# Expert table of the second half built from keys, look-ups and transposes spread over the dots, shares collected five dots later

## The edit

The second half's table is built from the key numbers as the search has them (one column for each pick, partitions by head and token) with codes in that layout, ahead of the spreading of the expert numbers. Its one-hots in the tile layout, which the look-ups need, are built and transposed later, four tiles at a time, behind dots 13 to 16; all of those transposes use one PSUM bank. The late look-ups move from dots 2, 3, 4, 14, 15, 16, 17 to dots 2, 4, 6, 17, 18, 19, 20, and the placing of blocks 1 and 2 from dots 4 and 17 to dots 6 and 20. The shares of a tile are spread and collected five dots behind its dot instead of two. Some code numbers are computed ahead of the search.

```diff
--- before.py
+++ after.py
@@ -79,7 +79,10 @@
 
 SHARE_BANKS = [3, 1]
 GATE_BANKS = [2, 1]
-LATE_LOOKS = {n: n - 1 for n in range(2, GROUP + 1)} | {n: n - 10 for n in range(14, 14 + GROUP)}
+LATE_LOOKS = {2 * g: g for g in range(1, GROUP)} | {13 + g: g for g in range(GROUP, 2 * GROUP)}
+LATE_TURNS = {9 + g: g for g in range(GROUP, 2 * GROUP)}
+COLLECT = 5
+PLACE_AT = {b: min(n for n in LATE_LOOKS if (LATE_LOOKS[n] + 1) * GROUP >= end) for b, (_, end) in enumerate(BLOCKS) if b}
 
 OUT_ORDER = list(range(HEADS, KD)) + list(range(HEADS))
 
@@ -164,6 +167,8 @@
         key_count = sb("key_count", [P, NKEYS], BF16)
         ident16 = sb("ident16", [P, P], BF16)
         idx_v = sb("idx_v", [P, TILES], U32)
+        pick_code = sb("pick_code", [P, TOPK])
+        pick_bits = sb("pick_bits", [P, 2, TOPK], U32)
         token_gates = sb("token_gates", [P, TILES, 2])
         psum = ctx.enter_context(nc.psum_tensor("psum", [P, 8, QC], F32))
         bank = [psum[:, i, :] for i in range(8)]
@@ -338,6 +343,8 @@
                 ns, base = slice(half * PAIRS, (half + 1) * PAIRS), CODE0 + half * CODE_HALF
                 G.iota(own_code[:, ns], [[CODE_STEP, PAIRS]], base=base, channel_multiplier=1, allow_small_or_imprecise_dtypes=True)
                 ins = G.iota(tile_code[:, ns], [[CODE_STEP >> 7, PAIRS]], base=base >> 7, channel_multiplier=0, allow_small_or_imprecise_dtypes=True)
+            G.iota(pick_bits[:, 0, :], [[0, TOPK]], base=0, channel_multiplier=1)
+            ins = G.iota(pick_bits[:, 1, :], [[1, TOPK]], base=CODE0 + CODE_HALF, channel_multiplier=0)
             ins.then_inc(S["codes_set"], 1)
 
 
@@ -466,11 +473,14 @@
             root(S_X2, "x2_mean", "x2_root")
             act.wait_ge(S["xn_ready"], 1)
 
-            def keep_turned(half):
-
-                for g in range(half * GROUP, (half + 1) * GROUP):
-                    act.wait_ge(S["turned_mm"], g + 1)
-                    A(turned_i[:, GROUP * g:GROUP * (g + 1), :].rearrange("p g n -> p (g n)"), bank[(7, 2)[g % 2]], ACT.Copy).then_inc(S["turned_out"], 1)
+            def keep_turned(g):
+
+                act.wait_ge(S["turned_mm"], g + 1)
+                A(turned_i[:, GROUP * g:GROUP * (g + 1), :].rearrange("p g n -> p (g n)"), bank[(7, 2)[g % 2] if g < GROUP else 0],
+                  ACT.Copy).then_inc(S["turned_out"], 1)
+
+            def keep_table(half):
+
                 act.wait_ge(S["table_mm"], half + 1)
                 A((table, table1)[half], bank[5 + half][:, 0:NKEYS], ACT.Copy).then_inc(S["table_out"], 1)
 
@@ -482,10 +492,12 @@
                 act.wait_ge(S["sc_ready"], half + 1)
                 A(sc[:, :, :].rearrange("p a n -> p (a n)"), bank[3][:, 2 * P:4 * P], ACT.Copy).then_inc(S["sc_out"], 1)
                 if half:
-                    keep_turned(0)
+                    for g in range(GROUP):
+                        keep_turned(g)
+                    keep_table(0)
                 act.wait_ge(S["top_sub"], half + 1)
                 A(gate[:, :], gate[:, :], ACT.Exp, accum_out=gsum[:, 0:1]).then_inc(S["gate_exp"], 1)
-            keep_turned(1)
+            keep_table(1)
 
 
             for n in range(TILES):
@@ -494,6 +506,8 @@
                 A(dot_act[:, n:n + 1], dot[:, 1, n:n + 1], ACT.Gelu_apprx_tanh, bias=dot[:, 0, n:n + 1]).then_inc(S["acts"], 1)
                 act.wait_ge(S["acts"], n + 1)
                 A(coef[:, n % 2, :], token_gates[:, n, :], ACT.Copy, scale=dot_act[:, n:n + 1]).then_inc(S["coef_set"], 1)
+                if n + COLLECT - 2 in LATE_TURNS:
+                    keep_turned(LATE_TURNS[n + COLLECT - 2])
                 act.wait_ge(S["coef_set"], n + 1)
                 act.wait_ge(S["tiles_hot"], 1 + [a <= n < b for a, b in BLOCKS].index(True))
                 if n >= 2:
@@ -693,21 +707,39 @@
                 step(V.tensor_reduce(key[:, :, :], hot, AX.X, ALU.add))
                 step(V.scalar_tensor_tensor(expert[:, :], key[:, 0, :], float(NKEYS), key[:, 1, :], ALU.mult, ALU.add))
 
-            def one_hots(half):
+            def split_experts(half):
 
                 V.tensor_scalar(eij[:, 0, :], idx[:, half, :], 7, None, ALU.logical_shift_right)
                 step(V.tensor_scalar(eij[:, 1, :], idx[:, half, :], NKEYS - 1, None, ALU.bitwise_and))
                 step(V.tensor_copy(eijf[:, half, :, :], eij[:, :, :]))
-                if half:
-                    dve.wait_ge(S["table_mm"], half)
-                    dve.wait_ge(S["turned_mm"], half * GROUP)
+
+            def tile_hots():
+
                 own = own_bits[:, 0, :].bitcast(F32)
                 for m in range(PAIRS):
-                    n = half * PAIRS + m
-                    V.tensor_scalar(hot_i[:, m, :], key_count[:, :], eijf[:, half, 0, m:m + 1], None, ALU.is_equal)
-                    ins = V.tensor_scalar(hot_j[:, m, :], key_count[:, :], eijf[:, half, 1, m:m + 1], own[:, n:n + 1], ALU.is_equal, ALU.mult)
+                    V.tensor_scalar(hot_i[:, m, :], key_count[:, :], eijf[:, 0, 0, m:m + 1], None, ALU.is_equal)
+                    ins = V.tensor_scalar(hot_j[:, m, :], key_count[:, :], eijf[:, 0, 1, m:m + 1], own[:, m:m + 1], ALU.is_equal, ALU.mult)
                     if m % GROUP == GROUP - 1:
                         ins.then_inc(S["hot_ready"], 1)
+
+            def pick_hots():
+
+                own = pick_bits[:, 1, :].bitcast(F32)
+                dve.wait_ge(S["table_mm"], 1)
+                dve.wait_ge(S["turned_mm"], GROUP)
+                for m in range(TOPK):
+                    V.tensor_scalar(hot_i[:, m, :], key_count[:, :], key[:, 0, m:m + 1], None, ALU.is_equal)
+                    ins = V.tensor_scalar(hot_j[:, m, :], key_count[:, :], key[:, 1, m:m + 1], own[:, m:m + 1], ALU.is_equal, ALU.mult)
+                    if m % GROUP == GROUP - 1:
+                        ins.then_inc(S["hot_ready"], 1)
+
+            def late_hots(g):
+
+                if g == GROUP:
+                    dve.wait_ge(S["table_mm"], HALVES)
+                for m in range((g - GROUP) * GROUP, (g - GROUP + 1) * GROUP):
+                    ins = V.tensor_scalar(hot_i[:, m, :], key_count[:, :], eijf[:, 1, 0, m:m + 1], None, ALU.is_equal)
+                ins.then_inc(S["hot_ready"], 1)
 
             def look(g):
 
@@ -743,6 +775,12 @@
             V.tensor_copy(ident16[:, :], ident)
             step(V.tensor_copy(own_bits[:, 1, :], own_code[:, :]))
             step(V.tensor_scalar(own_bits[:, 0, :], own_bits[:, 1, :], 16, None, ALU.logical_shift_left))
+            step(V.tensor_copy(pick_code[:, :], pick_bits[:, 1, :]))
+            for mask, shift, scale in ((T - 2, 1, CODE_STEP), (1, 0, P // 2), (P - T, 5, TOPK)):
+                step(V.tensor_scalar(pick_bits[:, 1, :], pick_bits[:, 0, :], mask, shift, ALU.bitwise_and, ALU.logical_shift_right))
+                step(V.scalar_tensor_tensor(pick_code[:, :], pick_bits[:, 1, :], float(scale), pick_code[:, :], ALU.mult, ALU.add))
+            step(V.tensor_copy(pick_bits[:, 0, :], pick_code[:, :]))
+            step(V.tensor_scalar(pick_bits[:, 1, :], pick_bits[:, 0, :], 16, None, ALU.logical_shift_left))
 
             def row_dots(n):
 
@@ -773,10 +811,14 @@
                 expert_of_pairs()
 
                 V.tensor_tensor(picks[:, 0], repeat(expert[:, :], 2 * HH), over(pattern("head_of"), TOPK), ALU.mult).then_inc(S["picks_ready"], 1)
+                if half:
+                    pick_hots()
                 dve.wait_ge(S["picks_mm"], half + 1)
                 V.tensor_copy(idx[:, half, :], bank[0][:, 0:PAIRS]).then_inc(S["idx_ready"], 1)
-                dve.wait_ge(S["idx_ready"], half + 1)
-                one_hots(half)
+                if half == 0:
+                    dve.wait_ge(S["idx_ready"], 1)
+                    split_experts(0)
+                    tile_hots()
                 dve.wait_ge(S["gate_exp"], half + 1)
                 step(V.reciprocal(gsum[:, 1:2], gsum[:, 0:1]))
                 step(V.tensor_scalar(gate[:, :], gate[:, :], gsum[:, 1:2], None, ALU.mult))
@@ -805,19 +847,25 @@
 
             for n in range(1, TILES):
                 row_dots(n)
-                if n >= 2:
-                    collect(n - 2)
+                if n >= COLLECT:
+                    collect(n - COLLECT)
+                if n == min(LATE_TURNS) - 1:
+                    dve.wait_ge(S["idx_ready"], HALVES)
+                    split_experts(1)
+                if n in LATE_TURNS:
+                    late_hots(LATE_TURNS[n])
                 if n in LATE_LOOKS:
                     look(LATE_LOOKS[n])
-                if n == GROUP:
-                    place_block(1)
-                if n == max(LATE_LOOKS):
-                    place_block(2)
-                mark_places(n - 1)
-
-            mark_places(TILES - 1)
-            collect(TILES - 2)
-            collect(TILES - 1)
+                for b in (1, 2):
+                    if n == PLACE_AT[b]:
+                        place_block(b)
+                if n >= COLLECT - 1:
```

(42 more changed lines are left out.)

## The computation

```python
def reference(x, ..., peer_w_q, peer_subkeys, peer_u, peer_v):
    for l in range(DEPTH):
        h = rmsnorm(x, norm_mix_g[l])
        proj = h @ w_in[l]
        ...
        x = x + jnp.concatenate([out_a, out_b], axis=-1) @ w_out[l]
        x = x + peer_ffn(rmsnorm(x, norm_ffn_g[l]), peer_w_q[l], peer_subkeys[l], peer_u[l], peer_v[l])
    return x

def retrieve(xblk):      # inside peer_ffn: 8 heads, 128 keys a side, 16 experts a head, rows of 2048
    t = xblk.shape[0]
    q = (xblk @ w_q).reshape(t, PEER_HEADS, 2, PEER_D_HALF)
    s = jnp.einsum('thpd,hpnd->thpn', q, subkeys).astype(jnp.float32)
    sv, si = lax.top_k(s, PEER_TOPK)
    cand = (sv[:, :, 0, :, None] + sv[:, :, 1, None, :]).reshape(t, PEER_HEADS, PEER_TOPK * PEER_TOPK)
    cand_id = (si[:, :, 0, :, None] * PEER_N_KEYS + si[:, :, 1, None, :]).reshape(t, PEER_HEADS, PEER_TOPK * PEER_TOPK)
    top_s, top_pos = lax.top_k(cand, PEER_TOPK)
    experts = jnp.take_along_axis(cand_id, top_pos, axis=-1)
    g = jax.nn.softmax(top_s, axis=-1).astype(xblk.dtype)
    u = u_tab[experts]
    a = jax.nn.gelu(jnp.einsum('thkd,td->thk', u, xblk))
    vv = v_tab[experts]
    return jnp.einsum('thk,thkd->td', g * a, vv)
```

## Baseline

| what | value |
|---|---|
| median of 3 runs | 407.01 us (406.59 to 407.06) |
| the profiled execution's own time | 408.6 us |
| its span, slowest core (core 1) | 406.8 us |
| spans of cores 0 to 3 / 4 to 7, median | 406.1 / 400.6 us |
| busy PE / DVE / ACT / POOL | 291.5 / 185.8 / 72.1 / 74.5 us |
| mean DMA rate | 320 GB/s, 129.98 MB |
| granted TensorE clock, core 1 | 0.721 |

### Its profile

How to read it: one execution, slowest core, us unless ns; L and a number is a source line. 1 busy time by engine, 2 the same in 40 slices (tenths; PEclk the granted TensorE clock), 3 DMA queues, 4 the chain that set the end, 5 groups by cost and what they waited for, 6 DMA issues and landing times. The chain is left out here.

```text
span 406.8 us, 4442 instructions; the slowest of 8 cores (399.1 to 406.8 us)
## 1 busy us (share of the span) xinstructions
PE 291.5 (72%) x1607; PEld 110.1 (27%) x1607; DVE 185.8 (46%) x518; ACT 72.1 (18%) x196; POOL 74.5 (18%) x93
## 2 busy tenths in 40 slices
PE   4879699999996454654757158688949796666755
PEld 1435364453321101221314132232312221111001
DVE  2280333510022002556815879999998774530001
ACT  2220323211020000002003043243323332110000
POOL 2000200000030000000553002123335544341000
PEclk9989789998998855866586555555687967555555
DMA  7999999999999999999999998689999999999993
GB/s 211 313 321 342 330 346 335 325 339 344 318 346 342 345 329 342 330 346 337 338 340 333 345 332 295 205 253 305 335 326 326 338 336 336 329 324 346 342 323 133
DMA packets 16750, 129.98 MB, mean 320 GB/s; under 512 B 2480, under 2 KB 3120, under 8 KB 5556
## 3 DMA queue, kind: packets, MB, share of 16 engines
q1 hardware_dynamic: 7352, 66.48, 49.1%
q0 software_dynamic: 9376, 63.22, 46.6%
HBM read 133.32 MB, written 0.26 MB: 328 GB/s over the span
## 5 line engine op out<-in xcount | busy, mean ns | idle before, releaser
L754 DVE CUSTOM_DVE_ANT_0 sq<-ring,psum 128x1024 f32<-128x1024 f32 x64 | 75.5, 1217 | 28.0 <-DMA ring<-in_peer_u,idx 14.3
L1089 PE MATMUL psum<-xt,ht 96*128 96x512 bf16 x128 | 55.1, 537 | 18.8 <-DVE dot L754 15.5
L1161 PE MATMUL psum<-ring,ht 128*32 128x512 f32 x248 | 51.9, 922 | 16.3 <-DMA ring<-in_peer_v,idx_v 16.3
L390 POOL DMA_INDIRECT ring<-in_peer_u,idx x32 | 30.2, 944 | 98.4 <-DVE idx L777 74.2
L387 POOL DMA_INDIRECT ring<-in_peer_v,idx_v x31 | 30.8, 995 | 81.7 <-DVE dot L754 52.1
L840 PE MATMUL psum<-ring,xt 128*32 128x256 f32 x256 | 28.4, 556 | 22.7 <-DMA ring<-in_w_pq 17.7
L981 PE MATMUL psum<-ring,ht 128*128 128x512 f32 x64 | 33.0, 640 | 0.0
L840 PE MATMUL psum<-ring,mixt 128*32 128x512 f32 x128 | 22.2, 831 | 14.2 <-DMA ring<-in_w_out 14.2
L1089 PEld LDWEIGHTS psum<-xt,ht 96*128 96x128 bf16 x128 | 9.3, 110 | 63.7 <-DVE dot L754 48.2
L866 PE MATMUL psum<-ring,ht 128*128 128x320 f32 x64 | 23.9, 500 | 0.0
L494 ACT ACTIVATE dot_act<-dot 128x1 f32<-128x1 f32 x32 | 9.4, 294 | 73.0 <-DVE dot L754 70.0
(11 more groups left out here) (234 smaller groups left out, 297.9 us busy)
## 6 DMA issues: line engine op xcount, KB each, us to landing
ring<-in_w_z SPq DMA_DIRECT2D x8, 2048.0 KB, 32.3
ring<-in_w_out SPq DMA_DIRECT2D x8, 2048.0 KB, 27.7
ring<-in_w_pq SPq DMA_DIRECT2D x7, 2048.0 KB, 42.3
ring<-in_w_lat SPq DMA_DIRECT2D x8, 832.0 KB, 19.5
ring<-in_w_uq SPq DMA_DIRECT2D x4, 768.0 KB, 27.2
xt<-in_xt SPq DMA_DIRECT2D x4, 512.0 KB, 11.9
ring<-in_w_ukv SPq DMA_DIRECT2D x2, 1024.0 KB, 26.9
ring<-in_w_pq SPq DMA_DIRECT2D x2, 1024.0 KB
```

The costliest lines, as they stand in the source:

```text
L390: G.indirect_dma_start(ring[:, (G0 + g) % SLOTS, :], None, d["peer_u"], bass.IndirectOffsetOnAxis(idx[:, half, pair:pair + 1], 0)).then_in ...
L754: V.tensor_tensor_reduce(junk[:, cs], ring[:, use % SLOTS, cs], psum[:, 4 + 2 * a:6 + 2 * a, :].rearrange("p b n -> p (b n)"), 1.0, 0.0, A ...
L1089: ins = MM(bank[4 + j], pick_row[0:PARTS * T, n % PAIRS].rearrange("p a n -> p (a n)"), x_rows[0:PARTS * T, QC * j:QC * (j + 1)], start=Tr ...
L1161: ins = MM(psum[T * j:T * (j + 1), 2, :], coefs[:, n, :], w[:, :, j, :], start=n == 0, stop=n == TILES - 2)
```

## Forecast, written ahead of the run

DMA was taken to set the end, so only its idle time could be won: 2.0 us of backlog less 0.6 us left 1.4 us, perhaps somewhat more from clock and backlog. Likeliest 407.0 - 1.8 = 405.2 us, range 402.9 to 406.9.

## Timing with the edit

New time over old: 1.0097, so slower.

The changed kernel takes 410.67 us (409.55 to 412.57, 4 runs) against 406.8 us (405.03 to 407.06, 4 runs) for the kernel before: ratio 1.0097, 95% interval 1.0061 to 1.0132. It is slower by 3.9 us. In the later sessions one die showed a slightly lower clock than the other in every run of the kernel before and in most of the others, so the experiments are given as medians with their ranges, without an interval, and each is compared with the kernel before of its own session.

What follows compares the result with a forecast made beforehand.

Steps and rivals of the forecast that it cites:

- What bounds the stretch: Where the change acts: VectorE is full, gathers are issued only once a dot frees its slot, only idle DMA time is winnable.
- The size of the hole: DMA idle time over 250 to 264 us, 1.4 + 2.0 us; the early idle time was to shrink by about 4 us.
- The earlier table: Ahead of the dots: one-hots right behind the picks 1.2 us, shorter wait before the merge; dots start about 2.1 us earlier.
- The failed step: From dot 15 on: late one-hots and a transpose delay TensorE's first row sum, next gather issued at 293.3 instead of 292.68 us.
- The way to slower that was named: Dots 15 and 16: late one-hots and transposes hold row sums over 2 us, DMA goes dry, 408.0 us; slower had chance 0.11.

## Looking back

### Why the prediction was wrong

The forecast was 405.2 us (402.9 to 406.9), faster than 407.0; measured were 410.67 us against 406.8 us. Main cause: at dots 13 to 16 TensorE waits, in the middle of its program, for one-hots that VectorE builds only after the dot in hand. Behind this wait in TensorE's order stand the token rows of the next dot, and at dots 15 and 16 a sum of rows ahead of them. VectorE then stands still for 1.47, 1.47, 3.45 and 3.77 us, 10.2 us in sum, slots come free late, and the DMA idles 8.4 us between 284 and 308 us, where it idled 0.4 us before. Moving only the transposes behind the next token's spreading removed it: 402.16 us against 409.54 us for the change and 404.82 us for the kernel before on the same chip. The same wait put alone into the kernel before, with no work added, cost 7.3 us (412.7 against 405.38 us).

Step by step:

- What bounds the stretch (VectorE's dots free slots, and only idle DMA time can be won) was right. The size of the hole was read too small: the DMA was said to run dry only from 250 to 264 us, 3.4 us in all, and yet about 4 us were counted as won back. On that core the DMA of the kernel before idles another 1.3 us from 264 to 268 us, and 6.3 us from 240 to 284 us. On core 3 the windows show 6.6 us idle in 240 to 284 us before and 2.9 us after, 3.7 us won; the profile of the change's repeat shows 4.4 us idle, 2.2 us won. So the size of about 4 us was met at best, and the way it was counted was not sound.
- The earlier table (one-hots right behind the picks, no transposes ahead of the table copy, together 2.1 us) was right: the merge of the tables stands 7.5 us behind the picks instead of 9.9 us, 2.4 us won.
- The failed step is the one on what the late transposes hold up. It charged them to the first sum of rows only, as a delay of the next gather by 0.6 us (293.3 instead of 292.68 us). The sum of rows was not the only thing behind them: the spreading of the next dot's token also was, and that fills the PSUM banks that the next dot reads. It stood in the sum at nothing. On the core that the count used, that gather was issued at 294.66 us, 2.0 us later instead of 0.6, and the next v gather at 301.47 instead of 295.46 us, 6.0 us later; with the transposes moved the two are issued at 288.68 and 291.85 us. In the kernel before, the spreading of the next token begins under the second half of the dot in hand; with the wait it starts only once the dot and the one-hots are done. That is 1.47 us exposed at each dot, and at two dots another 2.0 and 2.3 us, as the sum of rows (1.94 us) stood between transpose and spreading as well. With the sum put ahead of the transpose the long waits fell to 1.47 and 1.19 us, and the time to 405.52 us, level with the kernel before on the same chip (405.38 us): the sum behind the wait was 4.6 us of the 7.4 us between the two orders, the wait of the transposes in front of the token rows the other 2.8 us.
- What is left of the forecast without that step held: the change with only the transposes moved won 2.7 us (404.82 to 402.16 us), where the forecast had 1.8 us after taking 0.6 us off.
- The way to slower that was named (late one-hots and transposes hold the sums by over 2 us at dots 15 and 16, the DMA goes dry, 408.0 us) had the right place and the right wait, but only a part of what stands behind it, and too small a price: the sums were held, and the dots too, from dot 14 to dot 17. Slower as a whole had been given a chance of 0.11.
- VectorE's extra work, the natural suspect, costs little there: building the late one-hots twice, 2.6 us more work, took 403.27 us, against 402.77 and 402.16 us in two sessions without the doubling, so 0.5 to 1.1 us. With the transposes moved, the DMA share of core 3 over 284 to 290 us is 1.00, so the gathers are not waiting for VectorE there. The collection five dots behind is no cause either: the kernel at 402.16 us has it.

The Trainium skill, page "PSUM — Partial Sum Buffer", section "Engine vs sequencer instructions", says that TensorE can load weights early, but that its matmuls start and complete in program order. The trace agrees: the token's first matmul starts at 282.86 us, behind the transposes of 282.45 us that waited 2.50 us, though VectorE had ended the first half dot, which frees its banks, by 280.30 us.

The clock may have added to the stall. In the changed kernel TensorE was busy 3.62 of the 6 us from 284 to 290 us, the granted clock from 290 to 296 us was 0.50 (1.2 GHz), and both sums of rows that stood in line took 1.94 us. With the transposes moved TensorE was busy 5.57 of the 6 us, the clock of the next 6 us was 0.99, nearly all of it at 2.4 GHz, and the two sums took 1.80 and 1.06 us. In the kernel before, TensorE was busy 5.52 of the same 6 us and the clock of the next 6 us was 0.56, so the stall is not all that decides it. How much of the 7.4 us this is was not measured apart.

### What to carry to other kernels

When work is spread into a loop that two engines run in lockstep, write down for each engine what stands behind the new wait in its order, not only what the waiting instruction delivers. Here a consumer placed behind the work that prepares the next iteration left at most one wait, of 0.3 to 1.0 us, in front of the dots on each of the cores 0 to 3; placed ahead of that work, in the iteration of its producer, it undid the overlap of the loop, and a long operation behind the same wait (1.94 us) added its full length to the stall. And do not price an engine's added work and its added waiting alike: here 2.6 us more work on VectorE cost 0.5 to 1.1 us, while a wait without work cost 7.3 us.

### What the runs showed of the hardware that was not expected

Most of VectorE's idle time came through. The kernel before with nothing but the wait at dots 13 to 16 had VectorE idle for 8.7 us in front of four dots, and the whole time rose by 7.3 us, although a ring of 14 slots of 1 MB stands between the dots and the DMA. It is no fixed rate: with the sum of rows put ahead of the late transposes VectorE idled 5.6 us in front of the same dots, and the kernel took 2.8 us more than with the transposes moved out of the way (405.52 against 402.77 us). In the kernel with the wait alone core 3 issued no gather of the ring for 9.2 us:

```profile
289.14 0.94 POOL L390 DMA_INDIRECT ring<-in_peer_u,idx  x1 [3.02 <-DVE dot L754]
298.29 1.00 POOL L387 DMA_INDIRECT ring<-in_peer_v,idx_v  x1 [8.22 <-PE psum L1161]
```

Its DMA share fell to 0.22 around the end of that gap (window, length, busy us, clock, DMA share, GB/s):

```profile
296.00:302.00 6.00, 4.03 (x18) 1.45 (x10) 3.40 (x12) 0.59 (x2) 1.93 (x2) 0.50 0.22 23
```

Fourteen slots did not mean 14 gathers of reserve: in the kernel before a gather landed 9.6 us behind its issue in the median, and after 9.2 us without an issue the DMA was nearly out of work.
